# HGRN: a head's near sums placed into the 128x128 tile by four scalar-column instructions

### Which function is being tuned?

```python
def _hgrn2(q, k, logf, v, S0):
    ...
    def step(S, inp):
        qc, kc, lfc, vc = inp
        b = jnp.cumsum(lfc, axis=1)
        diff = b[:, :, None] - b[:, None, :]
        decay = jnp.exp(jnp.where(tri, diff, -jnp.inf))
        att = jnp.einsum('bthd,bshd,btshd->bhts', qc, kc, decay)
        o = jnp.einsum('bhts,bshv->bthv', att, vc) + jnp.einsum('bthd,bhdv->bthv', qc * jnp.exp(b), S)
        bC = b[:, -1]
        S_new = jnp.exp(bC)[..., None] * S + jnp.einsum('bshd,bshv->bhdv', kc * jnp.exp(bC[:, None] - b), vc)
        return S_new, o
```

### What was edited?

The slab `near_sum` was copied four times along the columns and multiplied by a 128x128 mask of zeros and ones (`placed`), and `far` was added by a second instruction. Now four instructions, one for each block of 32 columns, each compute `near_sum` times a scalar column (1 for the partitions of that block, 0 for the others) plus `far` of these columns, and write `att`. The buffer `placed`, its semaphore and the 128x128 mask go; a mask of 128 x 4 comes. TensorE's instructions and their order are unchanged.

```diff
-        place_mask = sb("place_mask", [P, P // BLK, BLK])
+        in_block = sb("in_block", [P, P // BLK])
...
-            sp.dma_start(place_mask[:, :, :], io["near_place"]).then_inc(s["mask_load"], 16)
+            sp.dma_start(in_block[:, :], io["in_block"]).then_inc(s["mask_load"], 16)
...
                 dve.tensor_reduce(near_sum, masked.rearrange("p l t -> p t l"), AX.X, ALU.add).then_inc(s["near_sum"], 1)
                 dve.wait_ge(s["near_sum"], n + 1)
-                dve.tensor_tensor(placed, near_sum[:, None, :].broadcast_to([P, P // BLK, BLK]), place_mask[:, :, :],
-                                  ALU.mult).then_inc(s["placed"], 1)
                 if n >= 2:
                     dve.wait_ge(s["av"], n - 1)
-                dve.wait_ge(s["placed"], n + 1)
-                dve.tensor_tensor(att[:, h % 2], placed.rearrange("p j t -> p (j t)"), far[h % 2], ALU.add).then_inc(s["att"], 1)
+                for j in range(P // BLK):
+                    cols = slice(j * BLK, (j + 1) * BLK)
+                    last = dve.scalar_tensor_tensor(out=att[:, h % 2, cols], in0=near_sum, scalar=in_block[:, j:j + 1],
+                                                    in1=far[h % 2][:, cols], op0=ALU.mult, op1=ALU.add)
+                last.then_inc(s["att"], 1)
...
-    place = np.repeat(t[:, None] // BLK == np.arange(P // BLK)[None], BLK, axis=1).astype(np.float32).reshape(P, P // BLK, BLK)
+    in_block = (t[:, None] // BLK == np.arange(P // BLK)[None]).astype(np.float32)
```

More of the change, by code:

```diff
@@ L209, in pass_projections @@
         near_sum = late[:, 2048 + NEAR * BLK:2048 + (NEAR + 1) * BLK]
-        placed = late[:, 2560:2560 + P].rearrange("p (j t) -> p j t", t=BLK)
         att = late[:, 3072:3328].rearrange("p (b t) -> p b t", b=2)
@@ L235, in pass_projections @@
         s = {n: sem(n) for n in (
-            "consts", "ident", "eps", "lam_load", "lam", "lb_load", "lb", "lb_exp", "mask_load", "near_sum", "placed", "leaf",
+            "consts", "ident", "eps", "lam_load", "lam", "lb_load", "lb", "lb_exp", "mask_load", "near_sum", "leaf",
             "x_scaled", "x_hi", "x_lo", "x_tok", "x_ss", "x_root", "x_rs", "w_hi", "w_lo",
@@ L2045, in shape_constants @@
     return {
-        "rope": rotary_table(), "level_mask": level, "near_mask": near, "near_place": place, "causal": causal, "new_mask": new_mask, "is_map": is_map,
+        "rope": rotary_table(), "level_mask": level, "near_mask": near, "in_block": in_block, "causal": causal, "new_mask": new_mask, "is_map": is_map,
         "run_go": np.tile((t % DEC_T != 0).astype(np.float32)[None], (P, 1)),
```

### What did one profiled run look like?

One profiled execution on the slowest core, in us unless ns is written; L12 is line 12 of the kernel. 1 busy time (PEld: TensorE's weight loads), 2 busy tenths in 40 slices (PEclk: granted clock), 3 DMA queues, 4 the chain that ended last, 5 costly groups with the idle time before them and its releaser, 6 DMA issues. The chain is left out here.

```text
span 1606.7 us, 29288 instructions
## 1 busy us (share of the span) xinstructions
PE 1509.9 (94%) x11204; PEld 1213.2 (76%) x11204; DVE 977.0 (61%) x2511; ACT 797.3 (50%) x1112; POOL 453.7 (28%) x572
## 2 busy tenths in 40 slices
PE   6999999989999999999999789999999959999998
PEld 5788888877788788778778656767777737777776
DVE  4323211226687888788787479888888856544432
ACT  4424332335666456556646467666666644332320
POOL 2333323333336535644654400000000012221220
PEclk9999999999999999999999979999999979999999
DMA  8543344346311111011110242010000038765642
GB/s 300 215 157 119 119 157 157 135 159 207 116 34 60 41 34 60 34 41 47 48 41 34 71 159 79 28 43 25 14 15 14 15 107 292 259 211 177 224 153 69
DMA packets 83115, 171.55 MB, mean 107 GB/s; under 512 B 9250, under 2 KB 20386, under 8 KB 82978
## 3 DMA queue, kind: packets, MB, share of 16 engines
q1 hardware_dynamic: 82978, 169.69, 30.9%
HBM read 113.03 MB, written 56.62 MB: 106 GB/s over the span
## 5 line engine op out<-in xcount | busy, mean ns | idle before, releaser
L92 PE MATMUL h_banks<-h_w_hi,h_x_hi 128*128 128x512 f32 x1088 | 434.7, 400 | 22.0 <-DVE h_x_lo L677 15.4
L94 PE MATMUL h_banks<-h_w_hi,h_x_lo 128*128 128x512 f32 x1088 | 425.2, 391 | 0.0
L93 PE MATMUL h_banks<-h_w_lo,h_x_hi 128*128 128x512 f32 x1088 | 425.0, 391 | 0.0
L92 PEld LDWEIGHTS h_banks<-h_w_hi,h_x_hi 128*128 128x128 f32 x1088 | 205.4, 189 | 64.4 <-DVE h_x_lo L677 15.8
L94 PEld LDWEIGHTS h_banks<-h_w_hi,h_x_lo 128*128 128x128 f32 x1088 | 204.9, 188 | 43.4
L93 PEld LDWEIGHTS h_banks<-h_w_lo,h_x_hi 128*128 128x128 f32 x1088 | 205.6, 189 | 39.5
L145 POOL TENSOR_TENSOR h_stage_or_levels<-h_stage_or_levels,h_qk_or_hgrn 128x128 f32<-128x128 f32 x192 | 132.9, 692 | 254.8 <-ACT h_stage_or_levels L613 254.8
L1138 ACT ACTIVATE p_scores<-p_scores,p_nmx 128x256 f32<-128x256 f32 (+15 forms) x128 | 153.1, 1196 | 6.4 <-DVE p_nmx L1189 6.1
L1274 PE MATMUL p_ops<-p_V,p_WT 128*128 128x128 f32 x1088 | 146.5, 280 | 8.6 <-ACT p_WT L1147 8.4
L687 DVE TENSOR_REDUCE h_ss<-h_xs_sq_or_tok 128x8 f32<-128x512 f32 x34 | 21.7, 681 | 212.1 <-ACT h_xs_sq_or_tok L508 212.1
L1274 PEld LDWEIGHTS p_ops<-p_V,p_WT 128*128 128x128 f32 x1088 | 132.6, 193 | 15.4 <-ACT p_WT L1147 13.9
(11 more groups left out here) (221 smaller groups left out, 2637.8 us busy)
## 6 DMA issues: line engine op xcount, KB each, us to landing
h_stage_or_levels<-in_w_in SPq DMA_DIRECT2D x32, 512.0 KB, 6.2
h_xs_sq_or_tok<-in_xT SPq DMA_DIRECT2D x17, 512.0 KB, 6.2
h_qk_or_hgrn<-in_x SPq DMA_DIRECT2D x17, 512.0 KB, 6.3
tmp_xh_s<-h_x_hi SPq DMA_DIRECT2D x17, 512.0 KB, 3.6
tmp_xl_s<-h_x_lo SPq DMA_DIRECT2D x17, 512.0 KB, 4.8
h_x_hi<-tmp_xh_s SPq DMA_DIRECT2D x17, 512.0 KB, 3.6
h_x_lo<-tmp_xl_s SPq DMA_DIRECT2D x17, 512.0 KB, 4.5
f_xt<-in_x SPq DMA_DIRECT2D x16, 512.0 KB, 4.6
```

What stands on the lines that cost most here:

```text
L92: eng.matmul(out, x_hi[:, k, :], w_hi[:, k, :], start=(k == 0), stop=False)
L93: eng.matmul(out, x_hi[:, k, :], w_lo[:, k, :], start=False, stop=False)
L94: mm = eng.matmul(out, x_lo[:, k, :], w_hi[:, k, :], start=False, stop=(k == KD - 1))
```

### How long did it take before?

| | before |
|---|---|
| time, median of 3 runs | 1613.44 us (1611.08 to 1613.78) |
| the profiled execution's own time | 1608.82 us |
| its span | 1606.7 us |
| TensorE matmul busy | 1509.9 us (94%) |
| TensorE weight load busy | 1213.2 us (76%) |
| VectorE busy | 977.0 us (61%) |
| ScalarE busy | 797.3 us (50%) |
| GpSimd busy | 453.7 us (28%) |
| mean granted TensorE clock | 0.982 |

### Did it help?

The edit saved 1.4% of the run time.

| | before | after |
|---|---|---|
| time, median | 1613.61 us (1611.08 to 1622.98, 4 runs) | 1592.26 us (1590.81 to 1595.4, 4 runs) |
| the profiled execution's own time | 1608.82 us | 1590.81 us |
| its span | 1606.7 us | 1588.7 us |
| VectorE busy | 977.0 us | 950.2 us |
| TensorE matmul busy | 1509.9 us | 1507.8 us |

The kernel became faster: the ratio of after to before is 0.986, 95% interval 0.9818 to 0.9902, which is 16 to 29 us.

A forecast was written before the change was run, and what follows sets the result against it. The prediction took TensorE's wait at L943 for VectorE's tile as what bounds the HGRN stage. 12 waits times about 1.5 us, some 18.5 us, off 1613.4 gave 1595 us, range 1590 to 1602.

The forecast's parts named there:

- TensorE's wait for head 0's tile is what the change can give back: HGRN stage, L943: TensorE waits 16.7 us in 12 waits, its weight load 21.8; time removed there should come off the end.
- The multiplication is late because it meets GpSimd with two SBUF operands; the new form will not be held: VectorE's L768, mostly 292 ns, sometimes 3797, reads SBUF twice beside GpSimd; L821, of the new form, keeps to 336 to 344.
- Four instructions take about 0.7 us and the tile is ready some two microseconds early: VectorE's new instructions: 0.7 us for four of 32 columns; tile ready near 649.2, TensorE asks at about 651.2.
- The transposes and the chain of the next tile move forward with the wait, so that the step shortens by all of it: Behind L943, transposes and the next tile's forget gate, exponentials and GpSimd products move forward; the chain shortens by the whole wait.
- 12 times about 1.5 us, 18.5 us in all: HGRN stage: 12 waits give back about 1.5 us each, between the two wait rows' totals, some 18.5 us.
- The way to the other side, 1618 us if the new instructions were held as well: New instructions held by GpSimd like L768, then 0.4 us longer than L773, 12 times: 1618 us; slower had chance 0.04.

### Why was the prediction right?

The main cause of the outcome: in 12 of 16 tiles VectorE's placing multiplication, which read two operands from SBUF, was held for 3.8 us in place of 0.29 by GpSimd's unbroken stream of products, and TensorE waited for the tile. The new instructions read the far part from PSUM, are not held, and the wait is gone. With the mask alone moved to PSUM and the old two instructions kept, the kernel took 1592.1 us; with the old instructions and one pause of 0.09 us a tile in GpSimd's stream, 1590.2 us; with the new four instructions reading a tile in SBUF in place of PSUM, 1650.0 us, part of which is a slower clock (below). This stands against 1592.3 us as changed and 1613.6 to 1616.2 us before.

- *TensorE's wait for head 0's tile is what the change can give back.* Right: it was 16.7 us in 12 waits, and there is none after.
- *The multiplication is late because it meets GpSimd with two SBUF operands; the new form will not be held.* Right, and no longer only argued: moving one operand out of SBUF frees it, moving one in holds it, with the start at the same 0.2 us into a GpSimd product in both. The Trainium skill, "SBUF — State Buffer", section "Who interferes with whom", has the rule that a VectorE instruction with two SBUF inputs contends with a GpSimd instruction that reads SBUF, and that one with at most one, outside VectorE's 2-port modes, does not; the runs agree with it. The Trainium skill, "SBUF — State Buffer", section "Summary: rules for kernel authors", says that the second one to issue blocks until the first finishes; here it was held for 3.8 us, through the one that ran and the six GpSimd instructions that followed it, and the measurement decides.
- *Four instructions take about 0.7 us and the tile is ready some two microseconds early.* Right: 0.72 us, and 2.0 us early.
- *The transposes and the chain of the next tile move forward with the wait, so that the step shortens by all of it.* Right: the step went from 31.13 to 29.46 us, and no other wait of TensorE took its place. VectorE now waits for TensorE at the forget gate instead: 29.4 us of idle time ahead of it, 7.6 before.
- *12 times about 1.5 us, 18.5 us in all.* This term was a little small, and 1.5 was a choice between the two wait rows (1.39 us a wait for TensorE, 1.82 for its weight load), not worked out. A step gave back 1.67 us: 1.53 between the tile's first level product and head 0's product, and 0.13 from there to the next transposes. Twelve make 20.0, and the stage got shorter by 20.2 us. The medians differ by 21.4 us; with an interval of 16 to 29 us, the last one or two cannot be told from noise.
- *The way to the other side, 1618 us if the new instructions were held as well.* They were not. With their third operand in SBUF they were, and this shows that the price, 0.4 us in 12 steps, was set too low: behind the first, held for 3.7 us, the third was held by the next GpSimd instruction too (1.25 us), a step took 1.0 us more than before where the clock stayed (32.1 for 31.1), TensorE waited in 15 tiles, and behind 11 of these waits its clock fell, at some 1.6 us each. This made 1650 us.

### What carries over to other kernels?

When one instruction's longest time is ten times its median, look at what another engine does in that moment before counting instructions: here one operand moved from SBUF to PSUM (1592.1 us), or a gap of 0.09 us in GpSimd's stream (1590.2 us), was worth as much as the new form (1592.3 us). A VectorE instruction with two SBUF operands beside a back-to-back GpSimd stream, held in 12 of 16 tiles here, is a risk where TensorE waits for it. The gain is the wait of the bottleneck engine (12 times 1.67 us), not the shortening of the held instruction (12 times 3.5 us), because TensorE had other work for the rest.

### What did the runs show of the hardware?

- Where the placing multiplication was held, this lasted to the first gap of GpSimd's stream, not to the end of the instruction that ran: 3.79 to 3.80 us in 12 tiles, 0.76 to 0.77 us with GpSimd made to pause for 0.09 us. GpSimd's products were not slowed by it (0.46 to 0.52 us, as beside the new instructions).
- It is not certain that an instruction is held. In the kernel before, 20 of the 64 multiplications came within a product: 12 were held, and eight took 0.34 to 0.45 us. The one at 494.44 us came 0.24 us into a product, as the held ones did, and got through at the end of that product:

```profile
494.20 0.46 POOL L145 TENSOR_TENSOR h_stage_or_levels<-h_stage_or_levels,h_qk_or_hgrn 128x128 f32<-128x128 f32 x1
494.44 0.36 DVE L768 TENSOR_TENSOR h_qk_or_hgrn<-h_qk_or_hgrn,h_place_mask 128x128 f32<-128x128 f32 x1
494.62 0.51 POOL L146 TENSOR_TENSOR h_stage_or_levels<-h_stage_or_levels,h_qk_or_hgrn 128x128 f32<-128x128 f32 x1
```

  Its moment does not tell it from the held ones within the 10 ns of these rows; what decides stays open.
- Longer VectorE instructions with two SBUF operands, which multiply the last levels of the next tile, met the same stream and took turns with GpSimd instead:

```profile
640.85 0.46 POOL L146 TENSOR_TENSOR h_stage_or_levels<-h_stage_or_levels,h_qk_or_hgrn 128x128 f32<-128x128 f32 x1
640.94 0.92 DVE L153 TENSOR_TENSOR h_stage_or_levels<-h_stage_or_levels,h_qk_or_hgrn 128x512 f32<-128x512 f32 x1 [1.21 <-ACT h_stage_or_levels L613]
641.27 0.91 POOL L145 TENSOR_TENSOR h_stage_or_levels<-h_stage_or_levels,h_qk_or_hgrn 128x128 f32<-128x128 f32 x1
641.78 0.95 DVE L154 TENSOR_TENSOR h_stage_or_levels<-h_stage_or_levels,h_qk_or_hgrn 128x512 f32<-128x512 f32 x1
```

  Each got through behind one product, and GpSimd's next product then took twice its 0.46 us. In the first pair of a step L153 and L154 took 0.68 to 0.69 us each, and it was GpSimd's first product that stood for 2.70 us beside VectorE's stream. So a VectorE instruction with two SBUF operands is not always held to a gap, and a GpSimd product can stand long too; neither was tested by a run.
- A scalar column from SBUF beside one SBUF tile and one PSUM tile does not bring the holding about: 239 to 249 ns in all 256, half of which came beside GpSimd's products.
- The kernel before had 12 waits of 1.36 to 1.72 us, and TensorE's granted clock stayed at 1.00 (2.4 GHz) in the 5 us behind each. With the new instructions reading a tile in SBUF there were 15 waits of 2.35 to 2.37 us: behind 11 of them the clock was at 0.50 (1.2 GHz) for some 3 us (33.7 us a step), and behind four it stayed at 1.00 (32.1 us a step).
